# Keys ahead of values for the last two blocks of a fused attention layer, with the forget columns woven between the key matmuls

## The edit

For blocks 14 and 15 the keys of both are now projected ahead of the values of both. The 8 forget columns are taken out of `values` for these two blocks and made by `logits`, three matmuls of 8 columns for each slice. They are woven between the keys of block 14: three behind each slice in the first half, nine in the second, where both slices of block 15 that belong to it follow. The two idle-matmul runs of 9 and 20 go, and five stay, moved behind the first scores. The turns, the cumulative sum and the offset now lie between the value matmuls. ScalarE's and VectorE's lists of this stretch are reordered. The small copies that `first_scores` needs, and head 0's value high half, come last on ScalarE; the first half of the first unit is split ahead of the exponentials. SP's waits and one DMA move. Since the key weights are free first now, Q and the `Ka` buffers lie over them and later buffers change places with them; this adds no instruction. `first_scores` is called behind the last values.

```diff
-    F_LOGIT, F_LN, F_SOFT, F_SUMMED, F_TOTAL, F_OFFSET, F_FULL, F_HIGH, F_LOW = range(1, 10)
+    F_MM, F_OUT = 1, 2
+    F_LOGIT, F_LN, F_SOFT, F_SUMMED, F_TOTAL, F_OFFSET, F_FULL, F_HIGH, F_LOW = range(3, 12)
...
-    Q_SEAT = NB - 2
-    seat = lambda n: n if n < NB - 2 else n + 2
+    seat = lambda n: n if n < NB - 2 else 2 * n - (NB - 1) + 2
+    q_seat = lambda u: NB - 2 + 2 * u
...
-        sp.wait_ge(mm_v, NB)
+        sp.wait_ge(mm_k, NB)
         sp.wait_ge(k_out_act, seat(NB - 3) + 1)
...
+        sp.wait_ge(k_out_act, seat(NB - 2) + 1)
+        sp.dma_start(by_block(Ka[0:HD, :])[:, NB - 2, :].bitcast(F32), K[0:HD, NB - 2, 0, :].bitcast(F32)).then_inc(keep["last_in"], 16)
         sp.wait_ge(f_stored, 32)
         sp.wait_ge(keep["rows_made"], 1)
         sp.dma_start(Ka[HD:HD + 2, :].bitcast(F32), dram["f"][:, 0, :]).then_inc(ka_in[0], 16)
-        sp.wait_ge(mm_k, NB - 1)
+        sp.wait_ge(mm_v, NB - 1)
         sp.dma_start(keep["unit_raw"][0][:].rearrange("p k a t -> p (k a t)"), io["w_units"][len(QA_UNITS)]).then_inc(keep["unit_in"][0], 16)
-        sp.wait_ge(k_out_act, seat(NB - 2) + 1)
-        sp.dma_start(by_block(Ka[0:HD, :])[:, NB - 2, :].bitcast(F32), K[0:HD, NB - 2, 0, :].bitcast(F32)).then_inc(keep["last_in"], 16)
...
-            for x, w, first, last in ((hi, WVh, True, False), (hi, WVl, False, False), (lo, WVh, False, True)):
+            first = 0 if n < NB - 2 else FOX_H
+            parts = ((ps_v[n % 2][0][:, first:FOX_H + 2 * P], slice(first, FOX_H + 2 * P)), (ps_v[n % 2][1][:, 0:2 * P], slice(FOX_H + 2 * P, FV)))
+            for x, w, opening, last in ((hi, WVh, True, False), (hi, WVl, False, False), (lo, WVh, False, True)):
                 for out, cols in parts:
-                    mm = nc.tensor.matmul(out, x, w[:, k, cols], start=first and k == 0, stop=last and k == KT - 1)
+                    mm = nc.tensor.matmul(out, x, w[:, k, cols], start=opening and k == 0, stop=last and k == KT - 1)
             return mm
+
+        def logits(n, k):
+            out, hi, lo = ps_v[n % 2][0][:, 0:FOX_H], xh[n % 2][:, k, :], xl[n % NX][:, k, :]
+            nc.tensor.matmul(out, hi, WVh[:, k, 0:FOX_H], start=k == 0, stop=False)
+            nc.tensor.matmul(out, hi, WVl[:, k, 0:FOX_H], start=False, stop=False)
+            return nc.tensor.matmul(out, lo, WVh[:, k, 0:FOX_H], start=False, stop=k == KT - 1)
 
         def open_block(n):
             pe.wait_ge(x_lo, n + 1)
...
-        def keep_busy(times):
-
-            for _ in range(times):
-                nc.tensor.matmul(ps_v[1][0][:], hH[:, 0, 0, :], hH[:, 0, 0:4, :], start=True, stop=True)
...
+        def turn_sum():
+            pe.wait_ge(kraw_done, NB - 1)
+            pe.wait_ge(f_step, F_SOFT)
+            nc.tensor.matmul(ps_k[0][:, 0:P], f[:].rearrange("p h m -> p (h m)"), tri, start=True, stop=True).then_inc(f_step, 1)
+
+        def offsets():
+            pe.wait_ge(f_step, F_TOTAL)
+            nc.tensor.matmul(ps_k[0][:, P:P + 1], earlier, total[:], start=True, stop=True).then_inc(f_step, 1)
+
+        last_keys = {NB - 2: {}, NB - 1: {4: lambda: turn(seat(NB - 3))}}
+        last_values = {NB - 2: {2: lambda: turn(q_seat(0)), 3: turn_sum, 5: offsets, 6: lambda: turn(seat(NB - 2))},
+                       NB - 1: {2: lambda: turn(q_seat(1)), 6: lambda: turn(seat(NB - 1))}}
         for n in (NB - 2, NB - 1):
             open_block(n)
+            open_keys(n)
             for k in range(KT):
-                if n == NB - 1 and k == KT // 2:
-                    turn(seat(NB - 3))
+                if k in last_keys[n]:
+                    last_keys[n][k]()
+                mm = keys(n, k)
+                if n == NB - 2:
+                    logit = logits(n, k)
+                    if k == KT // 2:
+                        open_block(NB - 1)
+                    if k >= KT // 2:
+                        logits(NB - 1, 2 * k - KT)
+                        logit = logits(NB - 1, 2 * k - KT + 1)
+            mm.then_inc(mm_k, 1)
+            if n == NB - 2:
+                logit.then_inc(f_step, 1)
+        pe.wait_ge(f_step, F_OUT)
+        for n in (NB - 2, NB - 1):
+            for k in range(KT):
+                if k in last_values[n]:
+                    last_values[n][k]()
                 mm = values(n, k)
             mm.then_inc(mm_v, 1)
-        open_keys(NB - 2)
-        for k in range(KT):
-            if k == KT // 2:
-                turn(Q_SEAT)
-            mm = keys(NB - 2, k)
-        mm.then_inc(mm_k, 1)
-        pe.wait_ge(f_step, F_SOFT)
-        nc.tensor.matmul(ps_v[0][1][:, 0:P], f[:].rearrange("p h m -> p (h m)"), tri, start=True, stop=True).then_inc(f_step, 1)
-        turn(Q_SEAT + 1)
-        open_keys(NB - 1)
-        for k in range(KT):
-            if k == 2:
-                pe.wait_ge(f_step, F_TOTAL)
-                nc.tensor.matmul(ps_v[1][1][:, 0:1], earlier, total[:], start=True, stop=True).then_inc(f_step, 1)
-            mm = keys(NB - 1, k)
-        mm.then_inc(mm_k, 1)
-        pe.wait_ge(v_done, NB)
-        keep_busy(9)
-        turn(seat(NB - 2))
-        before_last_turn()
-        keep_busy(20)
-        turn(seat(NB - 1))
-        keep_busy(5)
-
-    def scalar(act, before_last_norm):
+        before_scores()
```

```diff
-            nc.scalar.activation(f[:, :, m], first[:, 0:FOX_H], ACT.Copy, scale=r[:, n:n + 1])
+            if n < NB - 2:
+                nc.scalar.activation(f[:, :, m], first[:, 0:FOX_H], ACT.Copy, scale=r[:, n:n + 1])
...
+        def logits_out(n):
+            act.wait_ge(f_step, F_MM)
+            act.wait_ge(inv_done, n + 1)
+            return nc.scalar.activation(f[:, :, ORDER[n]], ps_v[n % 2][0][:, 0:FOX_H], ACT.Copy, scale=r[:, n:n + 1])
...
         split_hi(NB - 1)
         keys_raw(NB - 3)
         values_out(NB - 3)
         keys_out(NB - 4)
         norm(NB - 3, lambda: row_root(NB - 1))
-        values_out(NB - 2)
-        keys_out(NB - 3)
-        query_hi(0)
-        values_out(NB - 1)
+        keys_raw(NB - 2)
+        logits_out(NB - 2)
+        logits_out(NB - 1).then_inc(f_step, 1)
+        norm_square(NB - 2)
+        norm_root(NB - 2)
         act.wait_ge(f_step, F_LOGIT)
...
         nc.scalar.activation(f_abs[:], f_abs[:], ACT.Ln, bias=1.0).then_inc(f_step, 1)
+        keys_out(NB - 3)
+        query_hi(0)
+        keys_raw(NB - 1)
+        nc.scalar.activation(asked[:, 0:1], eps[:], ACT.Sqrt)
+        norm_hi(NB - 2)
         queries_out(0)
+        act.wait_ge(f_step, F_FULL)
+        nc.scalar.activation(f_hi[:].bitcast(F32R), f_all[:], ACT.Copy).then_inc(f_step, 1)
+        norm_square(NB - 1)
         query_hi(1)
-        nc.scalar.activation(asked[:, 0:1], eps[:], ACT.Sqrt)
-        keys_raw(NB - 2)
-        norm(NB - 2, lambda: queries_out(1), gate_high)
-        keys_raw(NB - 1)
-        norm(NB - 1, lambda: keys_out(NB - 2), lambda: nc.scalar.activation(asked[:, 1:2], eps[:], ACT.Exp))
+        keys_out(NB - 2)
+        norm_root(NB - 1)
+        values_out(NB - 2)
+        norm_hi(NB - 1)
+        queries_out(1)
+        nc.scalar.activation(asked[:, 1:2], eps[:], ACT.Exp)
         keys_out(NB - 1)
         nc.scalar.activation(keep["Ka"][0][0:HD, ORDER[NB - 1] * P:(ORDER[NB - 1] + 1) * P], ps_t[0][0:HD, 0:P], ACT.Copy).then_inc(keep["last_copied"], 1)
+        values_out(NB - 1)
+        before_heads()
...
+        norm_pre(NB - 2)
+        norm_sum(NB - 2)
+        dve.wait_ge(f_step, F_OUT)
+        nc.vector.tensor_tensor(f[:], f[:], f_bias[:].unsqueeze(2).to_broadcast([P, FOX_H, NB]), ALU.add).then_inc(f_step, 1)
+        norm_product(NB - 2)
         keys_out(NB - 3)
-        query_lo(0)
-        dve.wait_ge(v_done, NB)
-        nc.vector.tensor_tensor(f[:], f[:], f_bias[:].unsqueeze(2).to_broadcast([P, FOX_H, NB]), ALU.add).then_inc(f_step, 1)
-        queries_out(0)
         dve.wait_ge(f_step, F_LN)
         steps.settle(nc.vector.tensor_scalar(f[:], f[:], 0.0, None, ALU.min))
         nc.vector.tensor_tensor(f[:], f_abs[:], f[:], ALU.subtract).then_inc(f_step, 1)
+        query_lo(0)
+        dve.wait_ge(f_step, F_SUMMED)
+        nc.vector.tensor_copy(total[:], ps_k[0][:, P - 1:P]).then_inc(f_step, 1)
+        norm_lo(NB - 2)
+        queries_out(0)
+        dve.wait_ge(f_step, F_OFFSET)
+        steps.settle(nc.vector.tensor_copy(offset[:], ps_k[0][:, P:P + 1]))
+        nc.vector.tensor_scalar(f_all[:], ps_k[0][:, 0:P], offset[:], None, ALU.add).then_inc(f_step, 1)
+        norm_pre(NB - 1)
+        dve.wait_ge(f_step, F_HIGH)
+        nc.vector.tensor_tensor(f_lo[:], f_all[:], f_hi[:], ALU.subtract).then_inc(f_step, 1)
+        norm_sum(NB - 1)
         query_lo(1)
-        norm(NB - 2, gate_total, gate_full, gate_low)
         keys_out(NB - 2)
-        norm(NB - 1)
+        norm_product(NB - 1)
+        norm_lo(NB - 1)
+        queries_out(1)
         keys_out(NB - 1)
...
-            pe.wait_ge(keep["v_done"], NB)
+            pe.wait_ge(keep["v_done"], NB - 1)
...
         def heads():
```

(15 more changed lines are left out.)

80 lines of the change are left out of this document (35 added, 45 removed).

## What the kernel has to compute

```
h = _rms_norm(x, norm_g) * (1.0 + scale) + shift
(qa, ka, va, fa, za, ...) = split(h @ w_in)
qa, ka = _rms_norm(qa, fox_q_g), _rms_norm(ka, fox_k_g)      # per head of 64
log_f = log_sigmoid(fa + b_forget)                           # 8 columns, one per head
F = cumsum(log_f, axis=sequence)
logits = q.k / 8 + F[query] - F[key], causal
ya = softmax(logits) @ va
```

## Where the time went without the edit

| | us |
|---|---|
| three runs | 534.6, 536.17, 538.46 (median 536.17) |
| the profiled execution | 535.97 |
| span of its slowest core (6) | 534.4 |
| spans of all cores | 529.0 to 534.4 |
| TensorE busy | 481.0 (90%) |
| VectorE busy | 338.7 (63%) |
| ScalarE busy | 285.3 (53%) |

### Profiler output for the unedited kernel

How to read it: one execution, slowest core, us unless ns; L and a number is a source line. 1 busy time by engine, 2 the same in 40 slices (tenths; PEclk the granted TensorE clock), 3 DMA queues, 4 the chain that set the end, 5 groups by cost and what they waited for, 6 DMA issues and landing times.

```text
span 534.4 us, 10118 instructions; the slowest of 8 cores (529.0 to 534.4 us)
## 1 busy us (share of the span) xinstructions
PE 481.0 (90%) x3452; PEld 442.0 (83%) x3452; DVE 338.7 (63%) x517; ACT 285.3 (53%) x543; POOL 36.4 (7%) x28
## 2 busy tenths in 40 slices
PE   0279988999999999999889989879999999989996
PEld 0268977889999999997689989869899987989996
DVE  2477696556645344436576686667757777978782
ACT  1093323564646364557577674847677445774230
POOL 0000000000000000022001611001130000000000
PEclk9999999999999999999999999979999889999999
DMA  7999421226242122110355451311078454532701
GB/s 205 323 323 323 173 94 40 80 79 186 92 158 79 41 82 103 53 34 15 111 132 125 118 95 71 111 45 52 31 252 325 159 197 154 168 115 80 277 21 59
DMA packets 24893, 69.17 MB, mean 129 GB/s; under 512 B 2090, under 2 KB 12778, under 8 KB 21626
## 3 DMA queue, kind: packets, MB, share of 16 engines
q1 hardware_dynamic: 24844, 68.53, 40.9%
...
## 4 chain that ended last, share of the span: by engine, by line
PE 62%; DVE 14%; ACT 9%; issue 9%; DMA 3%; SPq 1%; DVEq 1%; ACTq 0%
PE bank L319 13%; PE bank L310 4%; PE bank L312 4%; PE bank L311 4%; PE bank L964 3%; DMA w_ada<-in_w_ada 3%; PE bank L982 2%; PE bank L359 2%; PE bank L970 2%; PE bank L948 2%; PE bank L1451 2%; PE bank L1452 2%; PE bank L1453 2%; DVE w_sum L646 2%; PE bank L949 2%
## 5 line engine op out<-in xcount | busy, mean ns | idle before, releaser
L310 PE MATMUL bank<-WK_hi,x_hi 128*128 128x512 f32 x128 | 52.9, 413 | 5.5 <-DVE WV_lo L638 5.5
L319 PEld LDWEIGHTS bank<-WV_hi,x_hi 128*128 128x128 f32 x256 | 47.4, 189 | 10.2
L319 PE MATMUL bank<-WV_hi,x_hi 128*128 128x264 f32 (+1 forms) x256 | 51.8, 284 | 0.0
L319 PE MATMUL bank<-WV_lo,x_hi 128*128 128x264 f32 (+1 forms) x256 | 51.7, 284 | 0.0
L319 PE MATMUL bank<-WV_hi,x_lo 128*128 128x264 f32 (+1 forms) x256 | 51.7, 283 | 0.0
L311 PE MATMUL bank<-WK_lo,x_hi 128*128 128x512 f32 x128 | 51.0, 398 | 0.0
L312 PE MATMUL bank<-WK_hi,x_lo 128*128 128x512 f32 x128 | 50.9, 397 | 0.0
L1199 DVE TENSOR_TENSOR Plo<-bank,Phi 128x512 fp32r<-128x512 f32 x48 | 31.6, 685 | 13.5 <-ACT Phi L1082 12.3
L964 PE MATMUL bank<-Phi,Vs 128*128 128x128 f32 x192 | 36.3, 279 | 3.7 <-DVE Y L1204 3.7
L319 PEld LDWEIGHTS bank<-WV_hi,x_lo 128*128 128x128 f32 x256 | 39.5, 189 | 0.0
L319 PEld LDWEIGHTS bank<-WV_lo,x_hi 128*128 128x128 f32 x256 | 39.4, 189 | 0.0
...
## 6 DMA issues: line engine op xcount, KB each, us to landing
...
```

What stands on the lines that cost most here:

```text
L310: nc.tensor.matmul(out, hi, WKh[:, k, :], start=k == 0, stop=False)
L319: mm = nc.tensor.matmul(out, x, w[:, k, cols], start=first and k == 0, stop=last and k == KT - 1)
```

## Forecast, written ahead of the run

Bound: the last two blocks' keys come last, so no projection covers their normalisations on ScalarE and VectorE and TensorE waits. 535.97 - 1.8 = 534.2, plus 0.2 for the median: 534.4 us; own range 532.8 to 535.6, overall 531.5 to 537.9.

## Measured

The edit hardly moved the run time (-0.43%).

The changed kernel took 535.57 us (median of 20 runs, 533.32 to 540.14); the kernel before took 537.65 (median of 20, 534.6 to 582.69). The ratio is 0.9957, its 95% interval 0.994 to 0.9975: 2.3 us less, between 1.3 and 3.2. That is within 1%. The forecast was 534.4 us against a median of 536.17, a ratio of 0.9967.

A forecast was written before the change was run, and what follows sets the result against it.

The forecast's parts named there:

- Weave, keys, values, waits: TensorE, blocks 14 and 15: forget matmuls 5.3 us, keys done at 241.7, values 15.2, waits 1.7, ending at 258.6.
- GpSimd's cast: Small cast, 4 partitions wide, holds up VectorE's low half of block 14's keys: 0.7 us added.
- GpSimd catches the first query's low half: Rival: VectorE 0.9 us later waits for the cast; some 1.0 us stays at the exit, 535.9, no change; chance 0.12.
- Low scores: Exit of the values: two small copies on ScalarE set at 259.9, head 0's first low scores start at 260.1.
- 2.1 us sooner: Head 0's low exponential on ScalarE, at 262.55 instead of 264.65.
- the unit's half beside GpSimd's product: VectorE splits the first unit's first half from 262.4 beside GpSimd's value product (261.0 to 263.4): 1.0 us lost, 264.5.
- Five idle matmuls cost nothing: Idle matmuls left behind the low scores, 1.2 us, end at 262.5, just ahead of the freed banks: no cost.
- 29 removed gain and cost nothing by themselves: The idle-matmul runs taken out stood before a wait, so removing them gains nothing by itself.
- the clock falls: Rival: fewer idle matmuls bring one clock fall on the slowest core, costing 3.4 us, 537.8; chance 0.15.
- signs of being wrong: Granted clock below 1.00 between 224 and 272, values ending after 260, or a gain at 263 gone by head 7.
- a wait of 1.5 to 2.1 us is too short to matter: Argument against a clock fall: no TensorE wait longer than this there, and 266 to 270, busy 2.49 of 4, kept 1.00.
- The gain goes through: From head 0 on the order is the same, so the 1.8 us handed to head 0 reach the total time.

The follow-up runs named there:

- pool_late: Changed kernel with GpSimd's two small casts into the queries' rows waiting for VectorE's last low half; untimed, first `Plo` 0.79 us sooner where the clock held.
- wait_order: Changed kernel with TensorE's wait for the rounded mask put behind its six other waits ahead of the first low score; untimed, first `Plo` at 44.94 to 44.98.
- consts_first: Changed kernel with ScalarE making rounded identity and mask ahead of the last values' copies; untimed, first `Plo` at 44.76 to 44.79, 0.2 us sooner.
- no_idle: Changed kernel without its five remaining idle matmuls; untimed, first `Plo` at 44.92 to 44.95 where the clock held, five of eight cores fell.

## Looking back

### Why the prediction came out as it did

One profiled execution says little of the clock, so I take it over many. For 24 runs of the kernel before, which were taken beside the experiments and not beside the changed kernel, and 19 of the changed one, I take the mean over the cores of the span, and of the span times one minus its granted clock:

| | mean span | slowest core | full-speed time lost |
|---|---|---|---|
| before | 533.65 | 536.31 | 7.7 |
| changed | 531.34 | 533.79 | 8.1 |

The mean span fell by 2.3 us, the slowest by 2.5, and 0.4 more was lost to the clock. The two profiled executions alone, with 5.4 and 7.7 us lost over 20 to 530, would have said that the change costs 2 us of clock; the many runs don't. The profiled execution of the kernel before was lucky.

Point by point, in offsets (the prediction's times less 223.21):

| step | forecast | measured, core 0 |
|---|---|---|
| forget matmul | 0.11 each | 0.11, the one straight behind a key 0.03, the next key 0.08 more |
| bias add | 0.3 | 0.28 |
| first query's low half ends | 18.4 | 18.7 |
| waits at the three turns (start to start, less the usual step) | 1.0, 0.3, 0.4 | 0.95, 0.2, 0.3 |
| last value matmul ends | 35.4 | 35.3 |
| mask set | 36.7 | 36.65 |
| low scores | 36.9 | 37.3 |
| exponential | 39.3 | 39.8 |
| first half of the unit ends | 41.3 | 41.2 |
| high `nmax` | 43.9 | 43.7 |
| first `Plo` | 45.2 | 44.97 |
| gain at head 0 | 1.8 | 1.96 |

- **Weave, keys, values, waits**: right, within 0.3 us. GpSimd's cast was priced at 0.7; pool_late measured 0.8. The rival that GpSimd catches the first query's low half did not occur: VectorE had started it at 241.07, and it took its usual 0.69 us although the first cast began at 241.60.
- **Low scores**: mis-sized by 0.4 us. I put 0.2 between the mask and the first score; it took 0.67, of which wait_order shows 0.5 to be further waits worked off. The exponential inherits it: 39.8 for 39.3.
- **"2.1 us sooner" at the exponential** was the wrong place to look for the gain. wait_order moved it by 0.5 and consts_first by 1.6, and `Plo` moved by 0.0 and 0.2. The prediction had the true bound in its next paragraph: the unit's half beside GpSimd's product, ending at 41.3. There its size was right for another reason than written: I had it start at 39.2 and take 2.1, and it started at 39.7 and took 1.52; the end is set by the product's end and not by the start.
- **Five idle matmuls cost nothing**: shown by no_idle.
- **29 removed gain and cost nothing by themselves**: in `Plo` they cost 0.2 to 0.3 us on the mean of that one execution, by the fall near 261 on three cores. The rival "the clock falls" did occur, and with it one of the prediction's own signs of being wrong, a granted clock below 1.00 between 224 and 272. It cost `Plo` 0.55 to 0.77 us, not 3.4. Part of the difference is that each fall lost 1.7 us of full speed and not 3.4. For the rest, VectorE and not TensorE has no gap in that stretch where the clock holds, so it, by this reading, hides TensorE's delay. The argument against the rival, that a wait of 1.5 to 2.1 us is too short to matter, failed: 2.06 was enough on three cores of eight.
- **The gain goes through**: over many runs it did. By the mean span it is 2.3 us against 1.96 at head 0; the 0.3 above it is within what the runs can tell. In the two profiled executions it did not, which is a second of the prediction's signs of being wrong. Core 0 at the low block's `nmax` of head 5, after and then before:

```profile
340.40 0.16 DVE L1233 TENSOR_REDUCE nmax<-tops 128x1 f32<-128x2 f32 x1 [0.18 <-DVE tops L1228]
```

```profile
341.07 0.15 DVE L1191 TENSOR_REDUCE nmax<-tops 128x1 f32<-128x2 f32 x1 [0.18 <-DVE tops L1186]
```

These are offsets 117.31 and 117.72, so 0.4 us are left of the 2.0. All five cores whose clock held at 260 fell at 319 to 321, for 1.7 us each, and the three that fell at 260 did not. Before, only core 5 fell near there, at 322 to 323. Core 0 from 319 to 325, after and then before:

```profile
319.00:325.00 6.00, 6.00 (x38) 5.61 (x39) 3.58 (x7) 2.29 (x6) 0.00 (x0) 0.72 0.13 41
```

```profile
319.00:325.00 6.00, 4.69 (x40) 4.21 (x39) 4.37 (x11) 3.30 (x11) 0.00 (x0) 1.00 0.49 156
```

That the loss to the clock is nevertheless about the same in sum (7.7 and 8.1) is what only the many runs say.
- **Predicted 534.4, measured 535.57**: the reference median was 536.17 over 3 runs and 537.65 over 20. Against that the forecast gain of 1.8 was 0.5 too small.
